# Turning the experts' tokens: quarter-row gathers and 32 by 32 block transposes on VectorE in place of TensorE transposes

### What does this kernel compute?

```python
def expert_choice_moe(h, router_w, w_gate, w_up, w_down):
    B, L, D = h.shape
    T = B * L
    tok = h.reshape(T, D)
    logits = (tok @ router_w).astype(jnp.float32)
    aff = jax.nn.softmax(logits, axis=-1)
    cap = max(1, min(T, CAPACITY_FACTOR * T // N_EXPERTS))
    gate, idx = lax.top_k(aff.T, cap)
    xs = tok[idx]
    hid = jax.nn.silu(jnp.einsum('ecd,edf->ecf', xs, w_gate)) * jnp.einsum('ecd,edf->ecf', xs, w_up)
    ye = jnp.einsum('ecf,efd->ecd', hid, w_down) * gate[..., None].astype(h.dtype)
    out = jnp.zeros_like(tok).at[idx.reshape(-1)].add(ye.reshape(-1, D))
    return out.reshape(B, L, D)
```

### Which lines change?

The tokens of experts 1 to 15 are gathered as quarter rows: `tok_rows` is seen as 4,096 pieces of 1 KB, and four indirect DMAs per expert put piece b of 32 slots on the 32 partitions of group b, at the column block of that group of slots. One VectorE transpose in 32 by 32 blocks, in place, over a view with a stride of eight elements, then puts D on the partitions; the row of D that lands on partition p in tile k is 8p + k, so the gate and up weights are loaded with the same numbering. ScalarE and VectorE split from SBUF in place of PSUM. The eight transposes on TensorE stay for expert 0 alone. A table of piece numbers is built once, during expert 0, from four small transposes on TensorE. The gather of the expert after next now comes ahead of the scatter of the expert before in GpSimd's order.

```diff
--- before.py
+++ after.py
@@ -78,6 +78,7 @@
     tok_dram = nc.dram_tensor("tok_rows", [2 * L, D], F32, kind="Internal").ap()
     v_dram = nc.dram_tensor("v_spill", [2, P, TT, DC], F32, kind="Internal").ap()
     acc_dram = nc.dram_tensor("acc_rows", [2 * L, D], F32, kind="Internal").ap()
+    tok_pieces = tok_dram.rearrange("t (b c) -> (t b) c", b=4)
 
     ctx = ExitStack()
     with ctx:
@@ -98,6 +99,10 @@
         RSTDF = at("rstd_f", 3.875, [P, TT + 2])
         AFF = at("affinity", 4.0, [P, TT, E])
         HALF_START = at("half_start", 6.625, [P, 1])
+        QUARTER = at("quarter_of_partitions", 6.65625, [P, 1])
+        PIECES = at("pieces_of_slots", 4.0, [P, E, 4], U32)
+        FOUR_TIMES = at("slots_four_times", 150, [E, 4, 4, P // 4])
+        NEXT_PIECES = at("pieces_to_gather", 7.8125, [P, 4], U32)
         NORMC = at("filter_norm_column", 7.5, [P, 2 * KC])
         RSUM = at("softmax_sum", 4.5, [P, TT])
         RMAX = at("softmax_max", 4.5625, [P, TT])
@@ -212,6 +217,7 @@
 
         EL = [at(f"expert_lo{j}", k, [P, 4, 512], F32R) for j, k in enumerate(raw_at)]
         XS = at("slot_tokens", 136, [P, D])
+        XS_BY_TILE = XS[:].rearrange("p (n k) -> p k n", k=KD)
         XST = (at("slot_tokens_T_hi", 140, [P, KD, P], F32R), at("slot_tokens_T_lo", 144, [P, KD, P], F32R))
         SG = at("silu_gate", 148, [P, 512])
         HID = at("hidden", 150, [P, 512])
@@ -284,8 +290,8 @@
 
         e_landed = sems("e_landed", RAWS)
         e_hi, e_lo, e_used = sem("e_hi"), sem("e_lo"), sem("e_used")
-        rows_next, xs_in, xsT_mm, xsT_hi, xsT_lo = (
-            sem("rows_next"), sem("xs_in"), sem("xsT_mm"), sem("xsT_hi"), sem("xsT_lo"))
+        rows_next, xs_in, xs_turned, xsT_hi, xsT_lo = (
+            sem("rows_next"), sem("xs_in"), sem("xs_turned"), sem("xsT_hi"), sem("xsT_lo"))
         silu_ready, hid_ready, hidT_mm, hidT_hi, hidT_lo = (
             sem("silu_ready"), sem("hid_ready"), sem("hidT_mm"), sem("hidT_hi"), sem("hidT_lo"))
         ye_ready, rows_done, added = sem("ye_ready"), sem("rows_done"), sem("rows_added")
@@ -421,8 +427,8 @@
                 return w_down[bass.ds(e, 1), a:a + n, k * 512:(k + 1) * 512].rearrange(
                     "o (t p) n -> p (o t) n", p=P), tiles, 512
             w = w_gate if kind == "gate" else w_up
-            return w[bass.ds(e, 1), k * 4 * P:(k + 1) * 4 * P, a:a + n].rearrange(
-                "o (t p) n -> p (o t) n", p=P), 4, n
+            return w[bass.ds(e, 1), :, a:a + n].rearrange(
+                "o (p t) n -> p (o t) n", p=P)[:, 4 * k:4 * k + 4, :], 4, n
 
         def place_of(kind, c, k):
             a, n = FC[c]
@@ -740,20 +746,20 @@
 
             def gather(e):
 
-                if not isinstance(e, int):
-                    pool.wait_ge(xs_in, e * 16)
-                    pool.wait_ge(xsT_mm, e)
-                pool.wait_ge(slots_ready, 2)
-                nc.gpsimd.tensor_copy(NEXT_ROWS[:], SLOTS[:, bass.ds(e, 1)]).then_inc(rows_next, 1)
+                pool.wait_ge(xs_in, (e - 1) * 64 + 16)
+                pool.wait_ge(xsT_lo, e)
+                pool.wait_ge(slots_ready, 5)
+                nc.gpsimd.tensor_copy(NEXT_PIECES[:], PIECES[:, bass.ds(e, 1), :].rearrange("p o a -> p (o a)")).then_inc(rows_next, 1)
 
                 pool.wait_ge(x2_mm, WO_DONE)
                 pool.wait_ge(rows_next, e)
-                pool.indirect_dma_start(XS[:], None, tok_dram,
-                                        bass.IndirectOffsetOnAxis(ap=NEXT_ROWS[:], axis=0)).then_inc(xs_in, 16)
+                for a in range(4):
+                    pool.indirect_dma_start(XS[:, a * 256:(a + 1) * 256], None, tok_pieces,
+                                            bass.IndirectOffsetOnAxis(ap=NEXT_PIECES[:, a:a + 1], axis=0)).then_inc(xs_in, 16)
 
             def scatter(e):
 
-                if not isinstance(e, int):
+                if not (isinstance(e, int) and e == 0):
                     pool.wait_ge(added, e * 16)
                 pool.wait_ge(slots_ready, 2)
                 nc.gpsimd.tensor_copy(DONE_ROWS[:], SLOTS[:, bass.ds(e, 1)]).then_inc(rows_done, 1)
@@ -772,16 +778,19 @@
                                     bass.IndirectOffsetOnAxis(ap=NEXT_ROWS[:], axis=0)).then_inc(xs_in, 16)
             nc.gpsimd.memset(HALF_START[:], 0.0).then_inc(pads_set, 1)
             pool.wait_ge(pads_set, 5)
-            pool.wait_ge(xs_in, 16)
-            pool.wait_ge(xsT_mm, 1)
             gather(1)
+            gather(2)
             scatter(0)
-            with pool.Fori(1, E - 1) as e:
+            with pool.Fori(2, E - 1) as e:
                 gather(e + 1)
-                scatter(e)
+                scatter(e - 1)
+            scatter(E - 2)
+            pool.wait_ge(slots_ready, 2)
+            nc.gpsimd.tensor_copy(NEXT_ROWS[:], SLOTS[:, E - 1:E]).then_inc(rows_next, 1)
+            pool.wait_ge(rows_next, E)
             pool.wait_ge(added, 16 * (E - 1))
-            pool.wait_ge(xs_in, 16 * E)
-            pool.wait_ge(xsT_mm, E)
+            pool.wait_ge(xs_in, 64 * (E - 1) + 16)
+            pool.wait_ge(xsT_lo, E)
             pool.indirect_dma_start(XS[:], None, acc_dram,
                                     bass.IndirectOffsetOnAxis(ap=NEXT_ROWS[:], axis=0)).then_inc(rows_back, 16)
             nc.gpsimd.tensor_copy(DONE_ROWS[:], SLOTS[:, E - 1:E]).then_inc(rows_done, 1)
@@ -1108,11 +1117,12 @@
                 if isinstance(e, int) and e == 0:
                     act.wait_ge(affT_mm, 2)
                     high(XST[0][:, 0:4, :].rearrange("p k n -> p (k n)"), PS[:, 6, :], rows_ready)
-                    act.wait_ge(xsT_mm, e + 1)
+                    act.wait_ge(xs_turned, e + 1)
                     high(XST[0][:, 4:8, :].rearrange("p k n -> p (k n)"), PS[:, 7, :], xsT_hi)
                     return
-                act.wait_ge(xsT_mm, e + 1)
-                high(XST[0][:].rearrange("p k n -> p (k n)"), PS[:, 6:8, :].rearrange("p a n -> p (a n)"), xsT_hi)
+                act.wait_ge(xs_turned, e + 1)
+                act.wait_ge(e_used, e * NB - SKIPPED - len(down_units(1)))
+                high(XST[0][:], XS_BY_TILE, xsT_hi)
 
             def gate_out(e, used):
 
@@ -1132,6 +1142,12 @@
                         act.wait_ge(aff_ready, 2)
                         for g in range(4):
                             nc.scalar.activation(LISTS[:, g, 0, :], TOP[32 * g:32 * g + E, :], ACT.Copy).then_inc(rows_ready, 1)
+                    if first and n == 2:
+                        act.wait_ge(pair_ready, 1)
+                        for a in range(4):
+                            part = nc.scalar.activation(FOUR_TIMES[:, a, :, :], PAIR[:, 1, 32 * a:32 * a + 32][:, None, :].to_broadcast([E, 4, P // 4]),
+                                                        ACT.Copy)
+                        part.then_inc(rows_ready, 1)
                     if n == (2 if first else 0):
                         xsT_high(e)
                     if n == 2 and not first:
@@ -1565,6 +1581,7 @@
             dve.wait_ge(norm_g_in, 16)
             for g in range(4):
                 steps.did(V.memset(HALF_START[32 * g:32 * g + 32, :], float(H * g)))
+                steps.did(V.memset(QUARTER[32 * g:32 * g + 32, :], float(g)))
 
             def row_scale(t):
 
@@ -1704,17 +1721,25 @@
 
             def xsT_low(e):
                 if isinstance(e, int) and e == 0:
-                    dve.wait_ge(rows_ready, 6)
+                    dve.wait_ge(rows_ready, 7)
                     low(XST[1][:, 0:4, :].rearrange("p k n -> p (k n)"), PS[:, 6, :],
                         XST[0][:, 0:4, :].rearrange("p k n -> p (k n)"), pair_ready)
                     low(EL[1][:, 2:4, :], EW[1][:, 2:4, :], ES[1][:, 2:4, :], e_lo)
                     dve.wait_ge(xsT_hi, 1)
                     low(XST[1][:, 4:8, :].rearrange("p k n -> p (k n)"), PS[:, 7, :],
                         XST[0][:, 4:8, :].rearrange("p k n -> p (k n)"), xsT_lo)
+                    dve.wait_ge(slots_mm, 3)
+                    V.tensor_scalar(PIECES[:].rearrange("p e a -> p a e"), PS[:, 4, 0:4 * E].rearrange("p (a e) -> p a e", a=4),
+                                    4.0, QUARTER[:], ALU.mult, ALU.add).then_inc(slots_ready, 1)
                     return
                 dve.wait_ge(xsT_hi, e + 1)
-                low(XST[1][:].rearrange("p k n -> p (k n)"), PS[:, 6:8, :].rearrange("p a n -> p (a n)"),
-                    XST[0][:].rearrange("p k n -> p (k n)"), xsT_lo)
+                low(XST[1][:], XS_BY_TILE, XST[0][:], xsT_lo)
+
+            def turn_tokens(e):
+                dve.wait_ge(xs_in, e * 64 + 16)
+                V.transpose(XS_BY_TILE, XS_BY_TILE).then_inc(xs_turned, 1)
+
+            TURN_AT = 12
 
             def dve_body(e, base, first, last=False):
                 for n in range(NB):
@@ -1730,6 +1755,8 @@
                         hidT_low(0, e)
                     if n == 11:
                         hidden(1, e, base)
```

(18 more changed lines are left out.)

### Where does the old version spend its time?

One profiled execution on the slowest core, in us unless ns is written; L12 is line 12 of the kernel. 1 busy time (PEld: TensorE's weight loads), 2 busy tenths in 40 slices (PEclk: granted clock), 3 DMA queues, 4 the chain that ended last, 5 costly groups with the idle time before them and its releaser, 6 DMA issues.

```text
span 1489.4 us, 18913 instructions
## 1 busy us (share of the span) xinstructions
PE 1467.0 (99%) x7042; PEld 1235.5 (83%) x7042; DVE 1189.5 (80%) x1024; ACT 819.8 (55%) x777; POOL 167.3 (11%) x119
## 2 busy tenths in 40 slices
PE   9999999999999999998999999999999999999996
PEld 8878888888888888888888888888888888888885
DVE  5688988896767766346888888888888888888886
ACT  6322232123622222333677777777777777777776
POOL 1000001000005200011110112011110121012101
PEclk9999999999999999999999999999999999999998
DMA  7210232623263255677999999999999999999997
GB/s 236 58 43 0 81 87 75 224 85 99 94 230 121 87 183 197 227 253 283 347 362 365 376 376 374 384 374 377 374 377 381 377 374 374 384 376 376 374 374 286
DMA packets 220971, 388.26 MB, mean 261 GB/s; under 512 B 8603, under 2 KB 87771, under 8 KB 220412
## 3 DMA queue, kind: packets, MB, share of 16 engines
q1 hardware_dynamic: 213692, 361.39, 68.4%
q0 software_dynamic: 7232, 26.22, 5.8%
HBM read 348.78 MB, written 38.80 MB: 260 GB/s over the span
## 4 chain that ended last, share of the span: by engine, by line
PE 71%; DVE 2%; DMA 0%; issue 0%; ACT 0%; POOLq 0%; POOL 0%; ACTq 0%
PE ps L1779 23%; PE ps L1781 22%; PE ps L1780 22%; PE ps L2162 1%; PE ps L2154 1%; PE ps L2199 1%; PE ps L2082 0%; PE ps L2064 0%; DMA slot_tokens<-tok_rows,rows_to_gather 0%; DVE top_index L1651 0%; DVE affinity_rows L1654 0%; DVE top_of_halves L1647 0%; DVE expert_lo L1207 0%; DVE tok_rows L1592 0%; ACT expert_hi L804 0%
## 5 line engine op out<-in xcount | busy, mean ns | idle before, releaser
L1207 DVE TENSOR_TENSOR expert_lo<-expert_raw,expert_hi 128x2048 fp32r<-128x2048 f32 (+1 forms) x285 | 597.5, 2110 | 92.1 <-ACT expert_hi L804 91.1
L804 ACT ACTIVATE expert_hi<-expert_raw 128x2048 fp32r<-128x2048 f32 (+1 forms) x285 | 506.5, 1778 | 177.8 <-PE ps L1781 174.0
L1779 PE MATMUL ps<-expert_hi,slot_tokens_T_hi 128*128 128x512 f32 (+1 forms) x768 | 289.8, 377 | 2.0 <-DVE slot_tokens_T_lo L1207 1.0
L1780 PE MATMUL ps<-expert_lo,slot_tokens_T_hi 128*128 128x512 f32 (+1 forms) x768 | 285.2, 371 | 0.0
L1781 PE MATMUL ps<-expert_hi,slot_tokens_T_lo 128*128 128x512 f32 (+1 forms) x768 | 285.2, 371 | 0.0
L1779 PE MATMUL ps<-hT_hi,w_hi 128*128 128x512 f32 x576 | 226.2, 393 | 1.0 <-DVE hT_lo L1219 1.0
L1781 PE MATMUL ps<-hT_hi,w_lo 128*128 128x512 f32 x576 | 224.3, 389 | 0.0
L1780 PE MATMUL ps<-hT_lo,w_hi 128*128 128x512 f32 x576 | 224.2, 389 | 0.0
L1779 PEld LDWEIGHTS ps<-expert_hi,slot_tokens_T_hi 128*128 128x128 f32 x768 | 144.1, 188 | 25.1 <-issue 4.0
L1781 PEld LDWEIGHTS ps<-expert_hi,slot_tokens_T_lo 128*128 128x128 f32 x768 | 144.2, 188 | 20.4
L1241 DVE SCALAR_TENSOR_TENSOR conv_sum<-a_padded,small_params,conv_sum 128x1024 f32<-128x1024 f32 x120 | 158.1, 1317 | 3.4
(11 more groups left out here) (314 smaller groups left out, 1843.6 us busy)
## 6 DMA issues: line engine op xcount, KB each, us to landing
expert_raw<-in_w_gate SPq DMA_DIRECT2D x64, 1024.0 KB, 8.7
expert_raw<-in_w_up SPq DMA_DIRECT2D x64, 1024.0 KB, 8.6
expert_raw<-in_w_down SPq DMA_DIRECT2D x64, 1024.0 KB, 8.1
expert_raw<-in_w_gate SPq DMA_DIRECT2D x32, 768.0 KB, 7.5
expert_raw<-in_w_up SPq DMA_DIRECT2D x32, 768.0 KB, 7.2
expert_raw<-in_w_down SPq DMA_DIRECT2D x32, 768.0 KB, 8.5
w_raw<-in_w_in SPq DMA_DIRECT2D x36, 512.0 KB, 4.8
gate_in<-gate_spill SPq DMA_DIRECT2D x22, 512.0 KB, 3.9
```

Source lines behind the costliest of these rows:

```text
L804: nc.scalar.activation(out, src, ACT.Copy, **scale).then_inc(s, 1)
L1207: V.tensor_tensor(out, src, high_part.bitcast(F32), ALU.subtract).then_inc(s, 1)
L1779: nc.tensor.matmul(out, a[0], b[0], start=first, stop=False)
L1780: nc.tensor.matmul(out, a[0], b[1], start=False, stop=False)
```

### What were the times without the change?

| | before |
|---|---|
| time, median of 3 | 1491.59 us (1491.0 to 1491.63) |
| span of the profiled execution | 1489.4 us |
| PE busy | 1467.0 us (99%) |
| DVE busy | 1189.5 us (80%) |
| ACT busy | 819.8 us (55%) |
| POOL busy | 167.3 us (11%) |
| 800 to 1400 us: PE busy | 599.00 of 600 us, granted clock 1.00 |
| 800 to 1400 us: DVE busy | 527.50 of 600 us |
| 800 to 1400 us: DMA | 376 GB/s |

### Faster or slower?

Run time went up by 0.97%.

The kernel became slower: 1506.06 us (median of 4, 1504.71 to 1507.67) against 1491.61 us before, a ratio of 1.0097 with a 95% interval from 1.0083 to 1.0111. The prediction of 1482 us, with a range that ended at 1490, failed in size and in direction.

What follows compares the result with a forecast made beforehand. The prediction took TensorE's matmuls, running without idle time, to bound the experts' stage. Its terms, -12 us for transposes, +2 for the new wait and +1 for expert 0, gave -9, near 1482 us, range 1476 to 1490.

Steps and rivals of the forecast that it cites:

- Removing eight transposes takes 0.80 us per expert, 12.0 us, off the path: TensorE's stream, experts 1 to 15: eight transposes of 0.80 us per expert leave, so 12.0 us come off the path.
- The new wait for the tokens' low part is 0.15 us: TensorE, before an expert's first product: low part ends 1041.88, wanted at 1041.81; some 0.15 us per expert, about 2 us.
- The low part takes 1.22 us, as before: VectorE, next expert's tokens: the low part's end stayed at 1041.88 us, with its subtraction at 1.22 us.
- The doubt about the stride: VectorE's added block transpose: 1.2 to 2.4 us, costing nothing up to about 2.4 us; over 4 us would make TensorE wait.
- Expert 0 costs up to 1 us more: Expert 0: four small transposes and a wider table of indices add up to 1 us.
- The weights are 15 units or 40 us ahead, and a deficit is paid from that: Weights' DMA queue: full buffers, some 15 units or 40 us ahead, should pay a small deficit per expert.
- The forecast's way to a slower kernel: VectorE's strided transpose over 4 us; TensorE waits some 2 us in 15 experts, about 1508 us; slower at all 0.10.

### Why was the prediction wrong?

The main cause of the slowdown is the stride. The changed kernel reads the turned tokens at every eighth float32, and VectorE's subtraction over them took 2.08 us in place of 1.22. It is the last piece of a chain on VectorE without a gap (9.16 us long, 8.30 without the stride), which TensorE waits for before the first product of experts 1 to 15. With the same kernel reading adjacent elements, and nothing else changed, the time fell from 1506.06 to 1493.04 us.

- **Removing eight transposes takes 0.80 us per expert, 12.0 us, off the path: wrong.** They were removed, but TensorE's stream without idle time wasn't the only limit at that place. The kernel before has its wait for the tokens' low part ahead of the three transposes of the hidden values, and that part was ready 0.13 us before they started, the same 0.13 us as in a kernel where TensorE did wait for it. The profile counted no idle time there, but from the start of these transposes to the next product it took 0.60 us, against 0.25 us where the low part had long been ready. With four of the eight transposes simply left out of the kernel before, 0.44 us of work went, 0.35 us of waiting came, an expert still took 47.7 us, and the time was 1491.95 us against 1491.43. The change moves that wait behind the hidden transposes (the last lines of the diff show it), which is what let 0.13 us per expert, 2 us in all, be earned once the stride was out.
- **The new wait for the tokens' low part is 0.15 us: the mis-sized term.** It compared the end of the low part (1041.88 us) with the start of the product that reads it (1041.81 once the transposes are gone), which is 0.07 us, and allowed 0.15. In the changed kernel and in its form with adjacent elements, that product started 0.60 us after the end of the low part. With these 0.60 us the same rows give a wait of 0.67 us, and 0.80 less 0.67 is the 0.13 us that an expert gained with adjacent elements. The profile shows that waiting in two pieces, 0.48 us ahead of the first product and 0.17 us ahead of the down chunk, for a down weight's low part, which the forecast hadn't seen. The second isn't a further loss: with seven eighths of the tokens' low part left out it was still there, and an expert took 0.83 us less than before.
- **The low part takes 1.22 us, as before: wrong, and the larger error.** The sum carried this duration over from a read of adjacent elements in PSUM to a strided read in SBUF. That is 0.86 us in each of 15 experts, 12.9 us. The doubt about the stride was raised for the transpose alone. There it was right in size (1.2 to 2.4 us forecast, 2.22 measured at the stride, 1.24 without) and harmless: with the transpose cut to 32 columns the time was 1506.62 us. The same stride in the splits, read again by ScalarE (2.22 us for 1.04) and VectorE (2.08 for 1.22), was not priced. The Trainium skill, page "SBUF — State Buffer", section "Door 1: The DMA port swizzle", says that SBUF has 16-byte lines, that each access that crosses to a new one pays, and that four float32 is how far one can stride for free. Eight float32 are 32 bytes, a new line for each element; the trace agrees, with 1.7 to 2.1 times the duration for the three passes. No run tried another stride, so where the free range ends isn't shown here.
- **Expert 0 costs up to 1 us more: not borne out, and too small to matter.** The four small transposes took TensorE 0.36 us at most, and from expert 0's first low part to expert 1's it is 42.50 us against 42.49. The 0.9 us that stand ahead of expert 1 lie before that, where TensorE's filler matmuls took 6.60 us against 5.18; they took 6.81 us in the kernel before with half of the transposes left out, so most of it is what differs from one execution to the next.
- **Nothing was counted for the end.** The span now ends 9.1 us behind the last store's issue, 5.9 before. With one gather of whole rows per expert in place of four of quarters it was 5.9 again, and the time 2.8 us lower.
- **The weights are 15 units or 40 us ahead, and a deficit is paid from that: half right.** In the changed kernel no wait for weights appears. But the kernel before already loaded an expert in 48.65 us and used it in 47.77, so the lead was shrinking, and it was smaller than 40 us: with adjacent elements and only an eighth of the tokens' low part written, TensorE took 46.94 us per expert, 2.0 us under the weights' 48.93. There the queue all but stopped waiting for TensorE at about 800 us and the lead was gone by about 1359 us, after 12 experts, an estimate of 24 us. Of the gain almost nothing stayed (1492.45 us). A form of this change that earned its whole 0.80 us per expert would meet the same limit, since that kernel earned 0.83 until then.

Together: 2 us earned, 13 us for the stride and 3.2 us at the end come to 14.2 us, against 14.45 us measured. The 13 us are themselves a difference of measured times; what the sum tests is the rest, 1.2 us, against 1.1 us measured (1493.04 us with adjacent elements, 1491.94 for the kernel before measured beside it).

The forecast's way to a slower kernel was a strided transpose of over 4 us that makes TensorE wait 2 us per expert, for which it gave 1508 us (its own terms give 1510). The measured 1506 came near that by luck: the transpose took 2.22 us and cost nothing, and the same stride cost the time elsewhere.

### What carries over to other kernels?

Before taking work off a busy engine, find what arrives last there, and count from the end of the producer to the start of the consumer (0.60 us here), not to zero; an engine that the profile shows without idle time can already stand at its next limit. Dropping a little of its work without a substitute (half of the transposes, here) is a cheap test of that. A layout change is priced at every pass that reads the new layout, and first at the pass on the path. Where the data streams beside the computation, compare the two paces per iteration before expecting more than the lead can pay.

### What did the runs show of the hardware?

- A stride of 32 bytes in float32 over 128x1024 in SBUF: ScalarE copy 2.22 us against 1.04; VectorE subtraction with one of two operands strided 2.08 us against 1.22; VectorE block transpose, strided on both sides, 2.22 us against 1.24.
- Without the stride the 32 by 32 block transpose runs at the pace of an ordinary pass over as many elements (1.24 us beside 1.22).
- 60 indirect gathers of 128 pieces of 1 KB instead of 15 of 128 pieces of 4 KB lengthened the end of the program by 3.2 us, after the last store had landed, and slowed the weights' stream from 48.6 to 48.9 us per expert, at the same bytes. Number and size were not varied apart.
- A matmul started 0.60 us after the end of the VectorE instruction it waited for; small transposes that waited for it started after 0.13 us, and the matmul behind them 0.60 us later.
- TensorE's busy time can hide such a wait: from the start of three small transposes to the next product it took 0.60 us where they stood behind a VectorE result that had just come, and 0.25 us where it had long been there. The profile shows no idle time in either.
- "issue" before a product can be a wait that the profile doesn't name: it went when the low part of the tokens was shortened.
